# First transfers regrouped, feed-forward norm summed by one product of ones, samples stored in two halves: one decoder layer on one Trainium2 core

## The chip, the core and the metric

The kernel runs on one core of a Trainium2 chip. The core has five instruction streams that run side by side and wait for each other by semaphores: TensorE (PE, products and transposes; its weight loads are shown apart as PEld), VectorE (DVE), ScalarE (ACT), GpSimd (POOL) and SyncE (SP). SP and ACT also issue the transfers; each has a queue of its own, and both queues share the same 16 DMA engines. The metric is the time of one execution in microseconds (us); less is better.

## What is computed

One layer of a decoder and a last norm, in fp32, for 256 new tokens of one prompt and 8 x 8 new tokens of eight samples: N = 320 tokens of D = 2048 numbers.

```python
h = rms_norm(x, norm1)
z = h @ w_in                                  # 2048 x 5120: u, q, f, i, g
pool_out, pool_new = pool_mix(u, cache_pool)  # trailing means over 2/4/8/16 tokens, a map per group
o, S_new = hgrn2_recurrence(q, 1 - forget(f), i, log(forget(f)), state_hgrn)   # 8 heads of 128
x = x + concat(pool_out, norm(o) * silu(g)) @ w_o
h2 = rms_norm(x, norm2)
x = x + (silu(h2 @ w_gate) * (h2 @ w_up)) @ w_down      # inner width 5632
return rms_norm(x, norm_f), pool_new, S_new
# pool_new: the last 15 rows of (cached rows, new rows) of u, for the prompt and for each sample
```

## The kernel before, in words

Everything is kept with features on the 128 partitions and the 320 tokens along the free side. A fp32 product is made as three faster ones: each weight and each activation is split into a rounded part (`_hi`) and a rest (`_lo`), and PE adds hi x hi, hi x lo and lo x hi. ACT makes the hi parts (`split_hi`, `first_piece`), DVE the lo parts (`split_lo`, `first_piece`). A *unit* is one block of 128 output columns: 16 k-tiles (11 in the down projection) of three products each, 128x128 weights against 128x320 activations. Units alternate between two weight slots, and SP loads the weights of a later unit as soon as its slot is split. The order of every stream is written out by hand; loops (`Fori`) run over pairs of units.

*Start.* The first two units are made together, k-tile by k-tile, while the tokens still arrive. The tokens (`xt`, three blocks of rows: prompt 0, prompt 1, samples) and the weights of these two units come in four quarters of four k-tiles each. For each k-tile, PE transposes the three token blocks into one of four PSUM banks (`x_transposes`, L461 and L462; products at L492 to L494), ACT writes `a_hi` (L841), ACT (even k) or DVE (odd k) copies the tile into the residual `x1` (L843, L1234), DVE writes `a_lo` (L1238). The weights' hi and lo parts are made a quarter at a time (L834, L1226). `x_transposes(k + 3)` stands ahead of the products of tile k. Ahead of all this PE runs products of ones (`keep_busy`, L467), two and then four of them, whose result is not used.

*Pool states.* For each of four channel groups, four PE transposes (L522, L523) turn the last 15 rows of all samples and of the prompt back to rows, ACT copies them, and ACT's queue stores 480 KB and 60 KB.

*Second norm.* POOL adds up squares of the residual; in the middle of the first gate unit three small products with a column of 1/D (`token_stats`, L441) give a mean per token; ACT and DVE make 1/sqrt with one Newton step of four instructions; DVE spreads it to diagonals, and in the second unit three products with ones (`to_all`, L447 to L450) copy it to all partitions.

*End.* In the last down projection (16 units) DVE adds the residual to each unit's result (`x2`), ACT scales it, PE transposes it behind the next unit (`y_tiles`, L763: two prompt blocks and the 64 sample tokens), ACT copies it to `yt`. POOL adds up the squares of all tiles but the last. Behind the last unit PE sums those (`column_means`, L784 and L779), then the squares of the last tile, which DVE has made meanwhile (L1616). Then follow sqrt, reciprocal, Newton step, the scaling of `yt` on DVE (L1630) and ACT (L1147) and six stores, four on SP's queue and two on ACT's:

```python
Y_DVE = ((0, slice(0, 512)), (0, slice(512, 1024)), (2, slice(0, D)), (1, slice(0, 1024)))
Y_ACT = ((0, slice(1024, D)), (1, slice(1024, D)))
```

Of the kernel before, what the change touches and what calls it, by code (L numbers as in the profile page):

```python
# [26 lines left out]
P = 128  # L27
# [3 lines left out]
QD = D // 4  # L31
# [64 lines left out]
def hybrid_kernel(nc, x_prompt, x_sample, cache_pool, state_hgrn, lb_param, norm1, w_in, w_pool, pool_scale,  # L96
# [12 lines left out]
    with ctx:  # L109
# [11 lines left out]
        def sem(name):  # L121
# [27 lines left out]
        wp, cache_t, st_s, st_p = passing([  # L149
            ("wp", [P, NG, 2, GC], F32), ("cache_t", [NB * CACHE, PW], F32),  # L150
            ("st_s", [NB * CACHE, PW], F32), ("st_p", [CACHE, PW], F32)])
# [6 lines left out]
            ("x2", [P, 2, N], F32), ("x2g", [P, 2, N], F32)])  # L158
        with ExitStack() as st:
# [14 lines left out]
            ("tails", [P, 2, NB * CACHE + CACHE], F32)])  # L174
# [19 lines left out]
        def pcol(name, i):  # L194
# [12 lines left out]
        x_loaded = [[sem(f"x_loaded{quarter}{i}") for i in range(3)] for quarter in range(4)]  # L207
        w_first = [sem(f"w_first{quarter}") for quarter in range(4)]
# [7 lines left out]
        xt_t, xres_act, ahi_ready, alo_ready = (  # L216
            sem(n) for n in ("xt_t", "xres_act", "ahi_ready", "alo_ready"))
# [18 lines left out]
        gate_act, hid_ready, hid_hi, hid_lo = (  # L236
            sem(n) for n in ("gate_act", "hid_ready", "hid_hi", "hid_lo"))
# [18 lines left out]
        def first_raw(quarter):  # L256

            both = raw[:, :, :].rearrange("p s x -> p (s x)")[:, 2 * quarter * QD:2 * (quarter + 1) * QD]
            return both.rearrange("p (k u c) -> p k u c", u=2, c=P)

        def side_by_side(w, quarter):
            return w[:, :, quarter * QD:(quarter + 1) * QD].rearrange("p u (k c) -> p k u c", c=P)

        QUARTERS = ((0, 4), (4, 8), (8, 12), (12, 16))
# [3 lines left out]
        Y_DVE = ((0, slice(0, 512)), (0, slice(512, 1024)), (2, slice(0, D)), (1, slice(0, 1024)))  # L268
# [64 lines left out]
        def load_x(eng, quarter, i):  # L333

            cols = slice(quarter * QD, (quarter + 1) * QD)
            rows, src = (P, x_prompt[0, i * P:(i + 1) * P, cols]) if i < 2 else (NS, x_sample.rearrange("b t d -> (b t) d")[:, cols])
            eng.dma_start(xt[0:rows, i, cols], src).then_inc(x_loaded[quarter][i], 16)


        def first_weights(eng, quarter):  # L340

            k0, k1 = QUARTERS[quarter]
            eng.dma_start(raw[:, :, :].rearrange("p s x -> p (s x)").rearrange("p (k c) -> p k c", c=2 * P)[:, k0:k1, :],
                          win_v[:, k0:k1, 0:2 * P]).then_inc(w_first[quarter], 16)

        @block.sync
        def _(sp):
# [17 lines left out]
            sp.wait_ge(first_lo, 2)  # L365
            sp.dma_start(raw[:, 0, :].rearrange("p (k c) -> p k c", c=P), win_v[:, :, 2 * P:3 * P]).then_inc(w2_loaded, 16)
            sp.dma_start(cache_t[:, :], cache_pool[0].rearrange("b t c -> (b t) c")).then_inc(cache_loaded, 16)
            sp.wait_ge(first_lo, 4)
# [20 lines left out]
            for i, (t, cols) in enumerate(Y_DVE):  # L389
                dst = y_prompt[0, t * P:(t + 1) * P, cols] if t < 2 else y_sample.rearrange("b t d -> (b t) d")[:, cols]  # L390
                sp.wait_ge(y_scaled_v, i + 1)
                sp.dma_start(dst, yt[0:(P if t < 2 else NS), t, cols]).then_inc(out_done, 16)
# [3 lines left out]
            sp.wait_ge(out_done, 16 * (2 + len(Y_DVE) + len(Y_ACT)))  # L396
# [3 lines left out]
        def _(pe):  # L400
# [36 lines left out]
            def token_stats(out_bank, parts, which, signal):  # L437

                for i, (t0, t1) in enumerate(((0, P), (P, TP), (TP, N))):
                    for src in parts:  # L440
                        last = pe.matmul(out_bank[0:t1 - t0, i:i + 1], src[:, t0:t1], meanc[:, which:which + 1],  # L441
# [1328 lines left out]
```

## Time and profile before

| what | value |
|---|---|
| timed runs | median 1422.78 us of 3 (1422.42 to 1422.89) |
| profiled execution | 1423.26 us, of which the span of the core's instructions is 1421.5 us |
| PE busy | 1400.6 us, 99% of the span |
| DVE, ACT, POOL busy | 777.9, 569.5, 220.7 us |
| moved by DMA | 214.50 MB, mean 151 GB/s |
| PE's share of the chain that ended last | 98% |

The span leaves out 1.8 us of the profiled execution. "Busy" is the sum of an engine's instructions; PE's overlap in its pipeline, so the distance from one start to the next tells its pace, not the length of one. The chain that ended last is followed back from the last instruction: what stands on it set the end.

### The profile page before, as it was taken

How to read it: one execution, taken by the hardware profiler on the slowest of the kernel's cores; microseconds unless marked ns; L12 is line 12 of the kernel's file. 1: busy time of each engine (PE TensorE's matmuls, PEld its weight loads, DVE VectorE, ACT ScalarE, POOL GpSimd, SP SyncE). 2: the span in 40 equal slices, each digit the busy share in tenths (PEclk: the TensorE clock that was granted, in tenths of full speed). 3: DMA queues.
4: the chain of work that ended last, by engine and by line, in shares of the span. 5: the costliest groups of instructions: out<-in, count | busy, mean ns of one | idle time of the engine just before them, and what ended most of it. 6: DMA issues, size and time to landing. Idle time of an engine off the chain costs nothing.

```text
span 1421.5 us, 28076 instructions
## 1 busy us (share of the span) xinstructions
PE 1400.6 (99%) x10256; PEld 1386.4 (98%) x10256; DVE 777.9 (55%) x1202; ACT 569.5 (40%) x924; POOL 220.7 (16%) x329
## 2 busy tenths in 40 slices
PE   8999999999999999999999999999999999999996
PEld 6999999999999999999999999999999999999996
DVE  5668888887755544444444444444444444444443
ACT  5545555555533333333333333333333333333343
POOL 0255555555322100000000000000000000000131
PEclk9999999999999999999999999999999999999998
DMA  8545565555555555545655555565554565554453
GB/s 237 167 135 156 161 168 160 149 149 153 161 148 148 148 148 148 148 130 145 172 146 148 148 138 143 148 166 158 143 157 119 151 175 153 149 148 138 123 142 115
DMA packets 408217, 214.50 MB, mean 151 GB/s; under 512 B 4205, under 2 KB 405821, under 8 KB 408124
## 3 DMA queue, kind: packets, MB, share of 16 engines
q1 hardware_dynamic: 388775, 202.01, 52.1%
q10 hardware_dynamic: 19413, 12.10, 2.9%
q8 instruction: 18, 0.29, 0.1%
q14 instruction: 11, 0.09, 0.0%
HBM read 206.20 MB, written 7.89 MB: 151 GB/s over the span
## 4 chain that ended last, share of the span: by engine, by line
PE 98%; DMA 1%; issue 0%; DVE 0%; ACTq 0%; DVEq 0%; ACT 0%
PE bank L416 31%; PE bank L418 30%; PE bank L417 30%; DMA xt<-in_x_sample 1%; PE bank L533 1%; PE bank L657 0%; PE bank L492 0%; PE bank L763 0%; PE bank L493 0%; PE bank L494 0%; PE bank L699 0%; PE bank L632 0%; PE bank L701 0%; PE bank L700 0%; PE bank L590 0%
## 5 line engine op out<-in xcount | busy, mean ns | idle before, releaser
L416 PE MATMUL bank<-a_hi,w_hi 128*128 128x320 f32 x2016 | 626.4, 311 | 2.8 <-issue 2.8
L418 PE MATMUL bank<-a_hi,w_lo 128*128 128x320 f32 x2016 | 623.0, 309 | 0.0
L417 PE MATMUL bank<-a_lo,w_hi 128*128 128x320 f32 x2016 | 622.8, 309 | 0.0
L1170 DVE TENSOR_TENSOR w_lo<-w_raw,w_hi 128x1024 fp32r<-128x1024 f32 (+1 forms) x412 | 459.0, 1154 | 133.9 <-ACT w_hi L807 132.6
L807 ACT ACTIVATE w_hi<-w_raw 128x1024 fp32r<-128x1024 f32 (+1 forms) x412 | 383.5, 968 | 159.4 <-PE bank L418 138.3
L416 PEld LDWEIGHTS bank<-a_hi,w_hi 128*128 128x128 f32 x2016 | 378.5, 188 | 4.2 <-issue 3.4
L417 PEld LDWEIGHTS bank<-a_lo,w_hi 128*128 128x128 f32 x2016 | 378.5, 188 | 0.7
L418 PEld LDWEIGHTS bank<-a_hi,w_lo 128*128 128x128 f32 x2016 | 378.4, 188 | 0.0
L416 PE MATMUL bank<-h_hi,w_hi 128*128 128x320 f32 x704 | 218.5, 310 | 0.0
L418 PE MATMUL bank<-h_hi,w_lo 128*128 128x320 f32 x704 | 217.4, 309 | 0.0
L417 PE MATMUL bank<-h_lo,w_hi 128*128 128x320 f32 x704 | 217.3, 309 | 0.0
L1741 POOL TENSOR_TENSOR sq<-x 128x320 f32<-128x320 f32 x15 | 10.8, 721 | 903.0 <-DVE x L1590 903.0
L417 PEld LDWEIGHTS bank<-h_lo,w_hi 128*128 128x128 f32 x704 | 132.3, 188 | 0.0
L416 PEld LDWEIGHTS bank<-h_hi,w_hi 128*128 128x128 f32 x704 | 132.3, 188 | 0.0
L418 PEld LDWEIGHTS bank<-h_hi,w_lo 128*128 128x128 f32 x704 | 132.3, 188 | 0.0
L1068 ACT ACTIVATE h_hi<-hid 128x320 f32 (+1 forms) x44 | 20.8, 472 | 238.2 <-DVE hid L1558 238.2
L1064 ACT ACTIVATE sg<-zg 128x320 f32<-128x320 f32 x44 | 20.8, 473 | 176.1 <-DVE zg L1179 176.1
L1592 DVE TENSOR_TENSOR x_res<-x_res,bank 128x320 f32 (+1 forms) x48 | 23.4, 488 | 121.0 <-PE bank L418 121.0
L1179 DVE TENSOR_TENSOR zu<-bank,rms_bc 128x320 f32<-128x320 f32 x44 | 21.6, 492 | 120.1 <-PE bank L418 120.1
L1179 DVE TENSOR_TENSOR zg<-bank,rms_bc 128x320 f32<-128x320 f32 x44 | 21.6, 492 | 85.0 <-PE bank L418 85.0
L1698 POOL TENSOR_TENSOR kp<-kp,t 128x64 f32<-128x64 f32 x96 | 42.7, 464 | 4.2
L1190 DVE TENSOR_TENSOR h_lo<-hid,h_hi 128x320 f32 (+1 forms) x44 | 21.7, 492 | 32.1 <-ACT h_hi L1068 32.1
(262 smaller groups left out, 1214.4 us busy)
## 6 DMA issues: line engine op xcount, KB each, us to landing
w_raw<-in_w_gate SPq DMA_DIRECT2D x44, 1024.0 KB, 5.6
w_raw<-in_w_up SPq DMA_DIRECT2D x44, 1024.0 KB, 5.6
w_raw<-in_w_down SPq DMA_DIRECT2D x64, 704.0 KB, 4.8
w_raw<-in_w_in SPq DMA_DIRECT2D x38, 1024.0 KB, 5.8
w_raw<-in_w_o SPq DMA_DIRECT2D x16, 1024.0 KB, 6.1
s<-in_state_hgrn ACTq DMA_DIRECT2D x8, 512.0 KB, 4.3
out<-sn ACTq DMA_DIRECT2D x8, 512.0 KB, 5.3
xt<-in_x_prompt SPq DMA_DIRECT2D x6, 256.0 KB, 9.0
```

Of the source, the lines that this page charges most:

```text
L416: pe.matmul(out, whi[:, par_, cols], r_hi, start=(k == 0), stop=False)
L417: pe.matmul(out, whi[:, par_, cols], r_lo, start=False, stop=False)
L418: last = pe.matmul(out, wlo[:, par_, cols], r_hi, start=False, stop=(k == last_k))
L533: last = pe.matmul(bk[:, 0:N], wp[:, g, kc, ct * P:(ct + 1) * P], pooled[:, kc, :], start=(kc == 0), stop=(kc == 1))
L807: act.activation(whi[:, par_, k0 * P:k1 * P], raw[:, par_, k0 * P:k1 * P], ACT.Copy)\
L1064: act.activation(sg[:, :], zg[:, :], ACT.Silu).then_inc(gate_act, 1)
L1068: act.activation(h_hi[:, j, :], hid[:, :], ACT.Copy).then_inc(hid_hi, 1)
L1170: dve.tensor_tensor(wlo[:, par_, cols], raw[:, par_, cols], whi[:, par_, cols].bitcast(F32), SUB)\
L1179: return dve.tensor_tensor(out, zb[par_][:, 0:N], rbc[:, :], MUL)
L1190: return dve.tensor_tensor(out_lo, src, out_hi.bitcast(F32), SUB)
L1592: dve.tensor_tensor(x1[:, j, :], x1[:, j, :], zb[par_][:, 0:N], ADD).then_inc(unit_read, 1)
L1698: last = pool.tensor_tensor(firsts, firsts, tl[l][:, c * m:(c + 1) * m, 2:3].to_broadcast([P, m, 2 ** l]), MUL)
```

## The change

The diff, cut to its core (PE, SP and ACT code for the start; the three other places).

```diff
+        CHUNKS = ((0, 2), (2, 4), (4, 8), (8, 12), (12, 16))
+        BEHIND = (1, 3, 7, 11)
+        X_ACT = tuple(range(2, KD, 2))
+        X_DVE = (0,) + tuple(range(1, KD, 2))
...
-        Y_DVE = ((0, slice(0, 512)), (0, slice(512, 1024)), (2, slice(0, D)), (1, slice(0, 1024)))
+        Y_DVE = ((0, slice(0, 512)), (0, slice(512, 1024)), (2, slice(0, HD)), (1, slice(0, 1024)))
...
+        def store_samples(eng, half):
+            eng.dma_start(y_sample.rearrange("b t d -> (b t) d")[:, half * HD:(half + 1) * HD],
+                          yt[half * NS:(half + 1) * NS, 2, 0:HD]).then_inc(out_done, 16)
...
-            for quarter in range(4):
-                load_x(sp, quarter, 0)
-                if quarter >= 2:
-                    load_x(sp, quarter, 1)
-                if quarter != 1:
-                    first_weights(sp, quarter)
+            for chunk in range(5):
+                if chunk >= 2:
+                    first_weights(sp, chunk)
+                load_x(sp, chunk, 0)
+                if chunk >= 2:
+                    load_x(sp, chunk, 1)
+                    load_x(sp, chunk, 2)
+                else:
+                    first_weights(sp, chunk)
...
+            sp.dma_start(pool_sample[0, :, 0:CACHE - TS, :], cache_pool[0, :, TS:CACHE, :]).then_inc(out_done, 16)
...
-            keep_busy(4)
+            keep_busy(1)
...
-            for k in range(AHEAD):
+            for k in range(2):
                 x_transposes(k)
             for k in range(KD):
-                if k + AHEAD < KD:
-                    x_transposes(k + AHEAD)
...
+                for ahead in ((2, 3) if k == 0 else (k + AHEAD,)):
+                    if ahead < KD:
+                        x_transposes(ahead)
...
-                    pe.transpose(TK[0:NB * CACHE, c * P:(c + 1) * P], tails[:, c, 0:NB * CACHE], ident)
-                    last = pe.transpose(TK[0:CACHE, TP + c * P:TP + (c + 1) * P], tails[:, c, NB * CACHE:], ident)
+                    last = pe.transpose(TK[0:NS + CACHE, c * P:(c + 1) * P], tails[:, c, :], ident)
...
-                token_stats(TV, (acc,), 0, stat_mm)
-
-            def rms_second_all():
-                pe.wait_ge(rms_diag, 2)
-                to_all(TK, rms_bcast)
+                pe.matmul(TV[:, 0:N], ones[:, :], acc[:, :], start=True, stop=True).then_inc(stat_mm, 1)
...
-                    pe.wait_ge(x2_acc, KD - 1)
-                    for bk in (TV, OT):
-                        pe.matmul(bk[:, 2:3], acc[:, N - P:N], meanc[:, 0:1], start=True, stop=True)
-                    column_means(TV, acc, y_early)
+                    def early_means():
+                        pe.wait_ge(x2_acc, KD - 1)
+                        column_means(TV, acc, y_early)
+                    unit(nd + KD - 2, 0, h_rhs, HALF_D, between=(None, y_tiles(KD - 3, 1, 1)))
+                    unit(nd + KD - 1, 1, h_rhs, HALF_D, between=(early_means, y_tiles(KD - 2, 0, 1)))
                     pe.wait_ge(last_sq, 1)
                     column_means(OT, sq, stat_mm)
...
-                step(dve.tensor_tensor(tmp, y, y, MUL))
+                step(dve.scalar_tensor_tensor(out=tmp, in0=y, scalar=-0.5, in1=y, op0=MUL, op1=MUL))
                 step(dve.tensor_tensor(tmp, tmp, mean, MUL))
-                step(dve.tensor_scalar(tmp, tmp, -0.5, 1.5, MUL, ADD))
-                step(dve.tensor_tensor(y, y, tmp, MUL))
+                step(dve.scalar_tensor_tensor(out=y, in0=tmp, scalar=1.5, in1=y, op0=ADD, op1=MUL))
```

- The first tokens and weights come in five chunks: two of 2 k-tiles, three of 4. In the last three the weights stand ahead of the tokens, and all of them are on SP's queue. DVE makes residual copies (0 and the odd tiles) behind `a_lo`, the last two behind the first lo piece of the next unit; ACT moves one of its square sums (`square(0, 1)`) out of the loop.
- Only the 8 new rows of each sample's pool state are transposed and stored; the 7 old ones go from DRAM to DRAM, on SP's queue ahead of the head loop's loads. ACT waits for this transfer too ahead of that loop.
- The values' transposes of each head stand behind the scores instead of ahead.
- For the second norm one product of ones adds the squares up on all partitions at once; sqrt, reciprocal and Newton step then work on 128x320 numbers.
- The sample tokens of tiles j and j + 8 lie side by side in one 128x128 block, transposed once behind the later of them: eight `y_tiles` have two transposes, eight have three. Samples are scaled as 128x1024 and stored as two 256 KB transfers, one on SP's queue, one on ACT's between its two others.

SP's queue at the start of the program, before: one row is one or more transfers in order (`xt` tokens, `w_raw` weights).

```order
L356 DMA cst<-in_consts 128x128
L337 DMA xt<-in_x_prompt 128x512
L343 DMA w_raw<-in_w_in 128x4x256
L337 DMA xt<-in_x_prompt 128x512 x3
L343 DMA w_raw<-in_w_in 128x4x256
L337 DMA xt<-in_x_prompt 128x512 x2
L343 DMA w_raw<-in_w_in 128x4x256
```

The same place of SP's queue in the changed kernel:

```order
L366 DMA cst<-in_consts 128x128
L342 DMA xt<-in_x_prompt 128x256
L353 DMA w_raw<-in_w_in 128x2x256
L342 DMA xt<-in_x_prompt 128x256
L353 DMA w_raw<-in_w_in 128x2x256
L353 DMA w_raw<-in_w_in 128x4x256
L342 DMA xt<-in_x_prompt 128x512 x2
L342 DMA xt<-in_x_sample 64x512
```

The first transfers are half as large, and the sample tokens of the later chunks now stand on this queue.

PE behind the last products of the program, before (`h` products, then transposes of `x2g`, then the column means):

```order
L418 MATMUL bank<-h_hi,w_lo 128x320
...
L763 MATMUL bank<-cst,x2g 128x128 x2
L763 MATMUL bank<-cst,x2g 64x128
...
L784 MATMUL bank<-mean_cols,acc 128x1 x2
L779 MATMUL bank<-mean_cols,acc 128x1 x2
L779 MATMUL bank<-mean_cols,acc 64x1
L779 MATMUL bank<-mean_cols,sq 128x1 x2
L779 MATMUL bank<-mean_cols,sq 64x1
```

The same place of PE in the changed kernel, from the middle of the last unit:

```order
L797 MATMUL bank<-mean_cols,acc 128x1 x2
L799 MATMUL bank<-mean_cols,acc 64x1 x2
L432 MATMUL bank<-h_hi,w_hi 128x320
...
L434 MATMUL bank<-h_hi,w_lo 128x320
L770 MATMUL bank<-cst,x2g 128x128 x2
L772 MATMUL bank<-cst,yt 128x128
L797 MATMUL bank<-mean_cols,sq 128x1 x2
L799 MATMUL bank<-mean_cols,sq 64x1 x2
```

The sum over `acc` has moved ahead of the unit's last nine products, the two extra products of L784 are gone, and both sums have one product more.

## Rows read from the trace of the kernel before

**Rows 1.** The page, the chain that ended last (4): shares of the span by engine.

```profile
PE 98%; DMA 1%; issue 0%; DVE 0%; ACTq 0%; DVEq 0%; ACT 0%
```

**Rows 2.** Windows at the start: busy us by engine, granted PE clock, DMA share, GB/s.

```profile
14.00:15.00 1.00, 0.00 (x0) 0.00 (x0) 0.00 (x0) 0.51 (x1) 0.00 (x0) 0.57 1.07 241
...
20.00:21.00 1.00, 1.00 (x6) 0.96 (x5) 1.00 (x2) 0.23 (x2) 0.00 (x0) 0.52 1.13 303
```

**Rows 3.** Timeline at the start: start us, duration, engine, line, [idle before it <- releaser].

```profile
4.53 3.70 PE L467 MATMUL bank<-ones_mat 128*128 128x512 f32 x8
...
9.49 1.06 ACT L834 ACTIVATE w_hi<-w_raw 128x1024 fp32r<-128x1024 f32 x1 [1.92 <-DMA w_raw<-in_w_in]
...
9.78 0.41 PE L461 MATMUL bank<-cst,xt 128*128 128x128 f32 x2 [1.55 <-DMA xt<-in_x_sample]
...
10.45 0.51 ACT L841 ACTIVATE a_hi<-bank,par 128x320 fp32r<-128x320 f32 x1
...
11.80 0.55 DVE L1238 SCALAR_TENSOR_TENSOR a_lo<-x_res,par,a_hi 128x320 fp32r<-128x320 f32 x1
...
15.57 1.23 DVE L1226 TENSOR_TENSOR w_lo<-w_raw,w_hi 128x1024 fp32r<-128x1024 f32 x1 [2.37 <-ACT w_hi L834]
15.60 0.66 PE L461 MATMUL bank<-cst,xt 128*128 128x128 f32 x2 [2.04 <-DMA xt<-in_x_sample]
...
35.26 0.39 PE L416 MATMUL bank<-a_hi,w_hi 128*128 128x320 f32 x1
```

**Rows 4.** DMA queues from 0 to 5, 7, 11 us: packets, MB, share (q1 SP, q10 ACT).

```profile
q1 hardware_dynamic: 285, 0.33, 42.7%
q10 hardware_dynamic: 130, 0.20, 10.5%
...
q1 hardware_dynamic: 792, 0.86, 54.3%
...
q1 hardware_dynamic: 1226, 1.59, 56.9%
q10 hardware_dynamic: 598, 0.87, 25.2%
```

**Rows 5.** Chain that ended last, in order of time: start us, us, what.

```profile
18.71 0.27 PE bank L492
...
22.22 0.15 PE bank L492
...
23.43 0.15 PE bank L492
...
54.74 0.11 PE bank L522
...
59.13 2.16 PE bank L533 x8
...
475.31 0.54 PE bank L441 x6
...
480.45 0.22 PE bank L447 x2
```

**Rows 6.** Timeline at the end, columns as in rows 3.

```profile
1403.64 0.88 POOL L1743 TENSOR_TENSOR acc<-acc,sq 128x320 f32<-128x320 f32 x1
...
1407.96 0.49 DVE L1616 TENSOR_TENSOR sq<-x 128x320 f32<-128x320 f32 x1
...
1408.65 0.81 PE L779 MATMUL bank<-mean_cols,sq 128*128 128x1 f32 x6
...
1410.41 0.16 DVE L1257 TENSOR_TENSOR stat<-stat 128x3 f32<-128x3 f32 x1
1410.61 0.17 DVE L1258 TENSOR_SCALAR stat<-stat 128x3 f32<-128x3 f32 x1
```

**Rows 7.** DMA queues from 1416 to 1417, then from 1418 to 1419 us, as in rows 4.

```profile
q1 hardware_dynamic: 16, 0.13, 64.6%
...
q10 hardware_dynamic: 84, 0.34, 85.5%
```

More of the change, by code:

```diff
@@ L206, in hybrid_kernel @@
                              "cache_loaded", "s0_loaded"))
-        x_loaded = [[sem(f"x_loaded{quarter}{i}") for i in range(3)] for quarter in range(4)]
-        w_first = [sem(f"w_first{quarter}") for quarter in range(4)]
+        x_loaded = [[sem(f"x_loaded{chunk}{i}") for i in range(3)] for chunk in range(5)]
+        w_first = [sem(f"w_first{chunk}") for chunk in range(5)]
         first_hi, first_lo, w2_loaded, w3_loaded, x_pad = (
@@ L435, in h_rhs @@
                 return h_hi[:, k, :], h_lo[:, k, :]
[L437 to L441, printed above, removed]
-                                         start=src is parts[0], stop=src is parts[-1])
-                last.then_inc(signal, 1)
             def to_all(out_bank, signal):
@@ L486, in _ @@
                 cols = slice(k * P, (k + 1) * P)
-                if k % 4 == 0:
-                    pe.wait_ge(first_hi, k // 4 + 1)
-                    pe.wait_ge(first_lo, k // 4 + 1)
+                for chunk in range(5):
+                    if k == CHUNKS[chunk][0]:
+                        pe.wait_ge(first_hi, chunk + 1)
+                        pe.wait_ge(first_lo, chunk + 1)
                 for u in range(2):
@@ L761, in go @@
                         bk = (SA, SB)[par_]
-                        for i, (t0, t1) in enumerate(((0, P), (P, TP), (TP, N))):
-                            last = pe.transpose(bk[0:t1 - t0, i * P:(i + 1) * P], x2g[:, par_, t0:t1], ident)
+                        for i in range(2):
+                            last = pe.transpose(bk[:, i * P:(i + 1) * P], x2g[:, par_, i * P:(i + 1) * P], ident)
+                        if half:
+                            last = pe.transpose(bk[:, TP:TP + P], sample_pair(j, 1), ident)
                         last.then_inc(y_tr, 1)
@@ L773, in ffn, with down_pair @@
+                def down_pair(j, half_of):
                     for k in range(2):
                         unit(nd + 2 * j + k, k, h_rhs, HALF_D,
-                             between=(None, y_tiles(2 * j + k - 1, 1 - k) if final else None))
+                             between=(None, y_tiles(2 * j + k - 1, 1 - k, half_of[k]) if final else None))
+                if final:
+                    with pe.Fori(2, KD // 4) as j:
+                        down_pair(j, (0, 0))
+                    down_pair(KD // 4, (0, 1))
+                    for j in range(KD // 4 + 1, KD // 2 - 1):
+                        down_pair(j, (1, 1))
+                else:
+                    with pe.Fori(1, KD // 2) as j:
+                        down_pair(j, (0, 0))
@@ L776, in ffn @@
                 if final:
                     def column_means(out_bank, src, signal):
-                        for i, (t0, t1) in enumerate(((0, P), (P, TP), (TP, N))):
-                            last = pe.matmul(out_bank[0:t1 - t0, i:i + 1], src[:, t0:t1], meanc[:, 0:1],
-                                             start=True, stop=True)
+                        for i in range(2):
+                            pe.matmul(out_bank[:, i:i + 1], src[:, i * P:(i + 1) * P], meanc[:, 0:1], start=True, stop=True)
@@ L810, in _ @@
             load_params(act, PARAMS[:1], norm1_loaded)
-            for quarter in range(4):
-                if quarter < 2:
-                    load_x(act, quarter, 1)
-                if quarter == 1:
-                    first_weights(act, 1)
-                load_x(act, quarter, 2)
+            for chunk in range(2):
+                load_x(act, chunk, 1)
+                load_x(act, chunk, 2)
             act.wait_ge(fill_done, 3)
@@ L824, in square @@
                 rows, at = (P if i < 2 else NS), 2 * i + half
-                for quarter in range(2 * half, 2 * half + 2):
-                    act.wait_ge(x_loaded[quarter][i], 16)
+                for chunk in ((0, 1, 2), (3, 4))[half]:
+                    act.wait_ge(x_loaded[chunk][i], 16)
                 after(act, ss_ready, squares[0])
```

231 lines of the change are left out of this document (123 added, 108 removed).

## Prediction

> **What bounds the kernel now.** I read the chain that ended last first. PE holds 98% of it [rows 1], so a change counts only where it shortens PE's stream, or the two ends at which PE waits. No other engine has a share that shows, and the 1% of DMA lies at the start, so the middle changes by PE's own instructions alone. The ends are the start, up to 35.26 us, when the third unit begins [rows 3], and the tail behind the last product.
>
> At the start, look at three idle times in a row. PE ends its products of ones at 8.2 us (4.53 + 3.70) and stands 1.55 us until the first sample tokens land; after the first products it stands 2.04 us until 15.60 for the second quarter's sample tokens [rows 3]. In that second wait the granted clock falls (0.57 on average over 14 to 15 us), and it is still at 0.5 until 20.96 us (0.52 over 20 to 21) [rows 2]: 1.2 instead of 2.4 GHz. One product then takes 0.27 us instead of 0.15; a k-tile, six products and three transposes, takes 1.21 us at full clock (22.22 to 23.43); three transposes are 0.33 of it, so a product is 0.147, and at half clock the tile is 6 x 0.27 + 0.66 = 2.28 [rows 5]. So the start is bound by landings until 15.6 us, and by the clock for five more.
>
> **The start, step by step.** The landings first. Before, the last pieces of the first quarter (weights at position 832 KB on SP's queue, sample tokens at 392 KB on ACT's) are used at 9.49 and 9.78 us [rows 3]; SP's queue had moved 0.86 MB by 7 us [rows 4], so a landing trails its place in the queue by about 2.5 us. In the changed kernel the first chunk ends at 448 KB and 200 KB. SP's queue had moved 0.33 MB at 5 us and 0.86 at 7, so 0.46 MB at 5.5; ACT's 0.20 MB at 5.0 [rows 4]. With 2.5 us: weights at 8.0, tokens at 7.5. The second chunk ends exactly where the first quarter did: 9.5 and 9.7. The third ends at 2376 KB of both queues (2.43 MB), moved at 11.0 us (1.59 + 0.87) [rows 4]: 13.4. The last two, 1.18 MB each at 241 to 303 GB/s [rows 2], land near 17.5 and 21.5.
>
> Now the engines. PE's products of ones are a quarter of eight instructions in 3.70 us [rows 3]: 0.9 us, over at 5.5. PE then has nothing until 7.5 and little until 9.7. Before, the clock fell in a wait of this kind, so I let it fall here, near 7, and come back once PE has worked without a gap for some time; before, it came back 5.4 us after the work resumed at 15.6. From 9.8 on PE has work without a gap at half clock. I put the return at 14.1, a little under before's 5.4 us, because the transposes from 7.5 on are work too.
> - ACT: weights of chunk 0 are half of 1.06, 8.0 to 8.5; `a_hi` 0.51, to 9.05. DVE: `w_lo`, half of 1.23, to 9.2; `a_lo` 0.55, to 9.75 [rows 3].
> - PE: tile 0, six products at 0.27 [rows 5], 9.8 to 11.4; transposes of tiles 2 and 3 to 12.7; tile 1 to 14.3. Tile 4's tokens are there (13.4), and so are those of tile 8, wanted at 19.1, and of tile 12, at 24.0.
> - Full clock: transposes of tile 4 and tiles 2 to 13, twelve times 1.21, to 28.8; tiles 14 and 15 have no transposes behind them, 2 x 0.88 (six products at 0.147): 30.6. A transpose of parameters, 0.15: the third unit starts at 30.7.
>
> That is 35.26 - 30.7 = 4.5 us earlier. No wait of the later units takes it back as far as I can see: the third unit's weights wait for DVE's third lo piece, due near 15 us; behind the chunks (21.5) their 1 MB lands near 26, and they are wanted at 30. Bounds: if the clock never falls, tiles 0 and 1 save 2 x 0.72 us and the start is bound by tile 4's tokens, about 1 us better; if the first chunk lands no earlier than before's first quarter, tile 0 starts 1.6 us later, but tile 1 then runs at full clock already (0.88 instead of 1.62): 1 us worse.
>
> **The middle.** Every transpose taken out of PE's stream is 0.11 us [rows 5]. Pool states: two fewer in each of four groups, 8 x 0.11 = 0.88. Sample tokens of the end: one fewer in eight of sixteen tiles, 0.88. Second norm: out go six instructions in 0.54 and three products of ones, 0.22 each for the first two (0.66 with the third at the same price); in comes one fp32 product over 320 columns, two instructions, and eight of that form take 2.16, so 0.54 [rows 5]: 0.66 saved. Together -2.4 us. It is no less, since nothing fills a PE slot here but PE; it could be more only if the removed wait on `rms_diag` had stood, and PE shows no idle there.
>
> At nothing I cost what lies beside PE's units of 7 us (48 products at 0.147). The 320-wide sqrt, reciprocal and Newton step stand on ACT and DVE in front of the gate's readout; no row shows a 320-wide reciprocal; at the price of `a_lo` (0.55) the chain adds some 2 us, at eight times that some 6; the third unit, which needs the bank, comes a whole unit of 7 us later, and the copy and the diagonals that stood in this chain are gone. If that cover is gone, PE waits 2 to 3 us. The move of the values' transposes swaps two pieces of PE work of the same length. A DRAM to DRAM transfer is not in this trace; it stands on SP's queue ahead of the head loop's 32 loads, with these queued behind it, and ACT, with its head loop queued behind, asks for it only four units of 7 us later; for 224 KB at even 0.03 MB a microsecond that is enough.
>
> **The tail.** `column_means(acc)` moves into PE's last unit. Before, it ran while DVE made `x2` and its squares; now it stands ahead of nine products. Eight instructions at 0.54/6 = 0.09 [rows 5]: +0.72. Its new wait does not stand: POOL is done at 1404.5, and the products end half a microsecond (`x2`) ahead of 1407.96, so the nine begin near 1406.1 [rows 6]; only they are queued behind. Behind the unit: before, the squares were ready at 1408.45 but PE began at 1408.65 [rows 6]: -0.13. One more product, two instructions: +0.18. One Newton instruction less, 1410.41 to 1410.61 [rows 6]: -0.20. Net +0.57.
>
> The stores: at 1416 to 1417 SP's queue moves the 64 sample rows in 16 packets, 0.13 MB in 64.6% of the engines' time, which is 0.20 MB a microsecond; at 1418 ACT's packets make 0.34 MB in 85.5%, 0.40 [rows 7]. The 512 KB of samples cost 2.6 us at the first price, 1.3 at the second. In two halves from both halves of the partitions, with rows as short as ACT's, they are nearest to the second price: -1.3, bounds 0 and -1.3. ACT now issues its last store some 0.4 us later, behind its half of the samples; the queues are full then, so nothing. Tail: -0.7.
>
> The Trainium skill speaks against this one: "DMA: Bandwidth & Descriptors", section "Rules for kernel authors", says that two transfers to disjoint partition halves are not worth splitting, since they run on the same 16 engines, one after the other in effect. By that rule the store saves nothing and the tail is 0.6 us longer than before; the 0.20 beside 0.40 MB a microsecond is not what it would lead one to expect, and it says nothing of 64 rows alone.
>
> **Sum.** 4.5 + 2.4 + 0.7 = 7.6 us. The profiled execution took 1423.26, 1.8 us of it outside the span and 0.5 above the median; so 1415.7 for a like execution, and **1415.2** for the median of 1422.78.
>
> **Rivals.** A difference of 0.2%, 2.85 us, is what can be told from none here.
> - *The clock stays at half as long as before, until 21 us.* For it: PE now does a quarter of the products of ones and idles from 5.5 on. Against: from 9.8 on it has no gap. From 14.1 to 21 PE does 3.0 tiles instead of 5.7, 2.7 x 1.21 = 3.2 us lost: 1418.4. Chance 0.12.
> - *The feed falls short.* Transposes now stand behind a tile's products, so two tiles (2.4 us) lie between them and their use, not three. Where a weight piece stands between, ACT needs 1.06, then DVE 1.23 and 0.55 [rows 3], 2.84: 0.4 us short, three times, and ACT's square sum at tile 8 about once more: 2 us, 1417.2. Chance 0.12.
> - *The halved store gains nothing.* 1416.5; chance 0.08 on its own.
> - *The regrouping does not do what it says:* all chunks land as the quarters did, the clock falls and returns as before. Only the middle and the tail are left, -3.1, of which the feed eats some: 1420.5, no change. Chance 0.05.
> - *Slower:* the clock stays at half through the whole first stage, because PE's gaps come earlier and each half-clock tile also waits for tokens. Each tile costs 1.07 more; the gain of 7.6 is gone 7.1 tiles of 2.28 beyond 14.1, so if half clock lasts past some 30 us. Through all fourteen it is 15.0 us more: 1430.2. Against: before, it returned while PE was in the same mixture of work. Chance 0.04.
>
> **Chances.** The forecast has 0.59, its own range 1413.5 to 1417. Faster by over 0.2% (below 1419.9) are the forecast and the first three rivals, 0.91; within 0.2% the fourth, 0.05; slower 0.04. From 1412.8 (clock never low, full store gain, a little more) to 1419 the range holds the forecast and those three, and leaves out some 0.15 with their edges.
>
> **What would show it.** The first products near 9.8 instead of 12.45 us and the third unit near 30.7; a granted clock of 0.5 that is over by 15 us; no idle PE at tiles 4, 8 and 12; two transposes instead of four, and one product of ones in two instructions; `column_means` ahead of nine products; stores without a stretch at half rate. I am wrong if the granted clock stays at 0.5 past 21, if PE waits on `a_lo` or `w_lo` in most tiles, or on the wide Newton step in the gate's third unit.

## The result and the profile after

| | before | changed |
|---|---|---|
| timed runs | median 1422.84 us of 4 (1422.42 to 1423.27) | median 1411.65 us of 4 (1411.44 to 1412.65) |
| profiled execution | 1423.26 us, span 1421.5 | 1412.65 us, span 1410.9 |

The ratio is 0.9923, with a 95% interval of 0.9906 to 0.9940: 11.2 us faster, where 7.6 were forecast, and 1.15 us below the range. The profiled execution of the changed kernel is the slowest of its four, so the two profiles differ by 10.6 us only.

The chain that ended last, by engine:

```profile
PE 95%; issue 1%; DVE 1%; DMA 1%; POOL 1%; ACT 0%; DVEq 0%; POOLq 0%; ACTq 0%
```

PE still holds it [rows 1]. The start, in the windows of [rows 2] and one in which PE waits:

```profile
11.00:12.00 1.00, 0.00 (x0) 0.00 (x0) 1.00 (x4) 0.86 (x1) 0.00 (x0) 1.00 1.09 286
14.00:15.00 1.00, 1.00 (x10) 0.99 (x9) 0.74 (x3) 0.43 (x1) 0.00 (x0) 1.00 1.08 223
20.00:21.00 1.00, 1.00 (x10) 1.00 (x9) 0.99 (x3) 0.78 (x2) 0.00 (x0) 1.00 1.12 298
```

and the timeline there, columns as in [rows 3]:

```profile
4.99 1.53 PE L479 MATMUL bank<-ones_mat 128*128 128x512 f32 x2
...
5.61 0.63 ACT L852 ACTIVATE w_hi<-w_raw 128x512 fp32r<-128x512 f32 x1 [0.64 <-DMA w_raw<-in_w_in]
...
8.16 0.38 PE L503 MATMUL bank<-a_hi,w_hi 128*128 128x320 f32 x1 [0.99 <-DVE a_lo L1266]
...
12.13 0.41 PE L473 MATMUL bank<-cst,xt 128*128 128x128 f32 x2 [1.32 <-DVE x_res L1256]
...
24.59 1.06 ACT L828 ACTIVATE w_hi<-w_raw 128x1024 fp32r<-128x1024 f32 x1 [0.51 <-DMA w_raw<-in_w_in]
...
27.19 0.39 PE L503 MATMUL bank<-a_hi,w_hi 128*128 128x320 f32 x1 [0.39 <-DVE a_lo L1266]
...
29.05 0.39 PE L432 MATMUL bank<-a_hi,w_hi 128*128 128x320 f32 x1
```

The granted clock is 1.00 in every window, in 11 to 12 us too, where PE does nothing. The first chunk's weights are in use at 5.61 us, the first transposes of tokens begin at 6.35, the first products at 8.16. PE waits for tile 4's tokens until 12.13 (the row names DVE's copy, which PE also waits for; the later executions below name the tokens themselves). A last wait, 0.39 us before 27.19, comes from ACT: it stands at `hi_piece` behind tile 13 until the third unit's weights land at 24.59, with `a_hi` of tile 14 queued behind it. SP's and ACT's queues up to 7 us, as in [rows 4]:

```profile
q1 hardware_dynamic: 1102, 0.98, 52.1%
q10 hardware_dynamic: 469, 0.39, 16.7%
```

The second norm in the timeline of PE, first of before, then of the changed kernel. What an inserted piece costs is read from starts: from the last product ahead of it to the second product behind it, less 0.147 us for each of the two products that start in between (the first of them is itself delayed):

```profile
475.01 0.31 PE L418 MATMUL bank<-a_hi,w_lo 128*128 128x320 f32 x1
475.15 0.71 PE L441 MATMUL bank<-mean_cols,acc 128*128 128x1 f32 x6
475.79 0.42 PE L416 MATMUL bank<-a_hi,w_hi 128*128 128x320 f32 x1
476.04 0.31 PE L417 MATMUL bank<-a_lo,w_hi 128*128 128x320 f32 x1
...
480.14 0.31 PE L418 MATMUL bank<-a_hi,w_lo 128*128 128x320 f32 x1
480.29 0.38 PE L447 MATMUL bank<-dg,ones_mat 128*128 128x128 f32 x2
...
480.82 0.43 PE L450 MATMUL bank<-dg,ones_mat 64*128 64x64 f32 x2
481.19 0.41 PE L416 MATMUL bank<-a_hi,w_hi 128*128 128x320 f32 x1
481.44 0.31 PE L417 MATMUL bank<-a_lo,w_hi 128*128 128x320 f32 x1
```

```profile
465.92 0.31 PE L434 MATMUL bank<-a_hi,w_lo 128*128 128x320 f32 x1
466.07 0.70 PE L747 MATMUL bank<-acc,ones_mat 128*128 128x320 f32 x2
466.36 0.55 PE L432 MATMUL bank<-a_hi,w_hi 128*128 128x320 f32 x1
466.75 0.31 PE L433 MATMUL bank<-a_lo,w_hi 128*128 128x320 f32 x1
```

Before, 476.04 - 475.01 - 0.29 = 0.74 and 481.44 - 480.14 - 0.29 = 1.01 us; now 0.54. The products of the units from 100 us to the second norm, which lie around the eight heads, in the view that groups instructions (the last column is the idle time ahead of them; "issue" is idle time in which the engine waited for nothing that the profile shows), first of before, then of the changed kernel:

```profile
L416 PE MATMUL bank<-a_hi,w_hi 128*128 128x320 f32 x484 | 151.5, 313 | 2.8 <-issue 2.8
```

```profile
L432 PE MATMUL bank<-a_hi,w_hi 128*128 128x320 f32 x488 | 153.1, 314 | 0.0
```

An idle time of 2.8 us, which stood in the profile of before and which the prediction passed over, is gone. The end of the changed kernel, columns as in [rows 6], and its queues from 1404 to 1406 us:

```profile
1394.79 0.50 PE L797 MATMUL bank<-mean_cols,acc 128*128 128x1 f32 x4
1395.22 0.28 PE L799 MATMUL bank<-mean_cols,acc 128*64 128x1 f32 x4
...
1397.59 0.49 DVE L1646 TENSOR_TENSOR sq<-x 128x320 f32<-128x320 f32 x1
1398.13 0.61 PE L797 MATMUL bank<-mean_cols,sq 128*128 128x1 f32 x4 [0.78 <-DVE sq L1646]
...
1400.30 1.15 ACT L1170 ACTIVATE yt<-yt,stat 128x1024 f32<-128x1024 f32 x1 [0.28 <-DVE stat L1290]
```

```profile
q1 hardware_dynamic: 79, 0.26, 55.9%
q10 hardware_dynamic: 95, 0.32, 47.7%
```

From the first scaling of `yt` to the end it is 1410.9 - 1400.30 = 10.6 us; before it was 1421.5 - 1411.01 = 10.5. While the halves of the samples are under way, both queues together move 0.29 MB a microsecond.

### The profile page after: what moved, and what is told of

Read it like the earlier page. It is cut to its first block, busy times and chain, and to the rows that moved or that the text cites. A ratio compares the mean times of both kernels' runs of the same rounds, so it can differ in the third digit from the quotient of the medians.

```text
span 1410.9 us, 27960 instructions
## 1 busy us (share of the span) xinstructions
PE 1394.0 (99%) x10224; PEld 1379.8 (98%) x10224; DVE 776.5 (55%) x1190; ACT 570.4 (40%) x926; POOL 219.4 (16%) x329
## 4 chain that ended last, share of the span: by engine, by line
PE 95%; issue 1%; DVE 1%; DMA 1%; POOL 1%; ACT 0%; DVEq 0%; POOLq 0%; ACTq 0%
PE bank L432 30%; PE bank L433 30%; PE bank L434 30%; DMA w_raw<-in_w_in 1%; PE bank L546 0%; POOL kp L1727 0%; PE bank L671 0%; PE bank L479 0%; PE bank L713 0%; PE bank L715 0%; PE bank L714 0%; PE bank L646 0%; PE bank L599 0%; PE bank L655 0%; PE bank L770 0%
## 5 line engine op out<-in xcount | busy, mean ns | idle before, releaser
L1727 POOL TENSOR_TENSOR kp<-kp,t 128x64 f32<-128x64 f32 x96 | 47.9, 518 | 4.2
```

The source lines that it names most:

```text
L1727: last = pool.tensor_tensor(firsts, firsts, tl[l][:, c * m:(c + 1) * m, 2:3].to_broadcast([P, m, 2 ** l]), MUL)
```

## Where the time went, and the experiments

The program falls into five legs, each read from the timeline: to the third unit; on to the first pool product; on to the second norm's first product; on to the first scaling of `yt`; and from there to the end of the span (the tail). All in us; the last column is the median of the timed runs and, behind it, the ratio to the kernel before on the same chip with its 95% interval. The forecast's row has the start in full and, behind it, what each leg was to change.

| kernel | third unit | to pool | to norm | to scaling | tail | median, ratio |
|---|---|---|---|---|---|---|
| before | 35.26 | 23.71 | 416.18 | 935.86 | 10.49 | 1422.84 |
| forecast | 30.7 | -0.44 | -0.44 | -0.97 | -1.3 | 1415.2 |
| changed | 29.05 | 23.28 | 413.74 | 934.23 | 10.60 | 1411.65, 0.9923 (0.9906 to 0.9940) |
| e1 | 28.62 | 23.26 | 415.63 | 934.31 | 10.38 | 1414.26, 0.9943 (0.9930 to 0.9957) |
| e2 | 34.40 | 23.70 | 413.56 | 935.86 | 10.48 | 1419.84, 0.9980 (0.9971 to 0.9989) |
| s1 | 33.21 | 23.27 | 413.23 | 934.23 | 10.36 | 1416.00, 0.9952 (0.9939 to 0.9966) |
| s3 | 29.92 | 23.27 | 413.15 | 934.24 | 10.22 | 1413.71, 0.9936 (0.9922 to 0.9950) |
| c0 | 29.87 | 23.27 | 413.62 | 934.24 | 10.30 | 1413.00, 0.9928 (0.9914 to 0.9942) |
| b1 | 29.35 | 23.26 | 413.19 | 933.48 | 10.42 | 1411.46, 0.9920 (0.9906 to 0.9933) |
| e6 | 29.42 | 23.26 | 416.93 | 934.24 | 10.45 | 1415.94, 0.9949 (0.9935 to 0.9962) |
| e7 | 28.98 | 23.27 | 413.17 | 934.24 | 18.94 | 1421.23, 0.9986 (0.9977 to 0.9995) |
| e3 | 28.35 | 23.27 | 413.16 | 934.24 | 10.68 | 1412.33, 0.9926 (0.9913 to 0.9940) |
| s4 | 30.11 | 23.28 | 413.26 | 934.23 | 10.52 | 1412.56, 0.9928 (0.9914 to 0.9941) |
| b2 | 29.25 | 23.28 | 413.22 | 933.62 | 8.93 | 1410.09, 0.9911 (0.9896 to 0.9926) |
| e10 | 29.18 | 23.26 | 413.33 | 933.62 | 10.31 | 1411.70, 0.9922 (0.9908 to 0.9935) |

A leg that an edit doesn't touch repeats within 0.1 us on the way to the pool and to the scaling, 0.6 in the heads and 1.5 at the start (where it hangs on when the third chunk and the third unit's weights land). The 0.6 of the heads have a source: in the changed kernel and in c0 PE waits once, 0.5 us, for POOL (`vm`), in the others not. The legs therefore tell more than the totals: the unedited kernel's median on the second chip is 1.35 us higher than on the first.

### The heads: e1, e2, e6

e1, the values' transposes put back ahead of the scores:

```diff
                 sample_thrice(TK, k_rep).then_inc(k_tr, 1)
+                pe.wait_ge(unit_read, n)
+                pe.wait_ge(v_thrice, r + 1)
+                pe.transpose(TV[:, 0:P], vv[:, 0:P], ident)
+                pe.transpose(TV[:, P:TP], vv[:, P:TP], ident)
+                sample_thrice(TV, v_rep).then_inc(v_tr, 1)
                 pe.wait_ge(mp_lo_s, HEADS)
```

and the same five lines taken out behind the scores. e2 does the opposite in the kernel before. e6 puts them ahead of the last score group alone:

```diff
+                pe.transpose(TV[:, 0:P], vv[:, 0:P], ident)
...
                 for l in range(4):
                     last = level(SB, l * P, l)
```

> The changed kernel with the values' transposes put back ahead of the scores in each of the 8 heads, nothing else. Theory: in the kernel before, the first product behind the narrow score products started about 0.25 us late in each head, and the values' transposes between them take this gap away; put back, 8 x 0.25 = 2.0 us return: 1413.6 us instead of 1411.6, with the product of the second norm at about 468.2 us instead of 466.2 and all before the heads unmoved. Rival: the move only swaps two pieces of PE work of one length and the 2 us have another source: 1411.6 us.

> The kernel before with this one move alone, the values' transposes behind the scores. Theory: 8 gaps of 0.25 us go, 1420.8 us instead of 1422.8. Rival: 1422.8 us, because the move pays only together with other parts of the change, or not at all.

> The changed kernel with the values' transposes ahead of the last group of scores, so that 32 narrow products stand last before the unit in each head. Theory: it is narrow products last before the unit that make its first product late, 0.25 us in each of 8 heads: from the first pool product to the second norm 415.6 us as with the transposes ahead of all scores (413.2 to 413.7 in the changed kernel), 1413.8 us. Rival: what counts is that PE does not wait for the values ahead of its first scores: 413.5 us as in the changed kernel, 1411.6 us.

The same row of e1, and of e2:

```profile
L432 PE MATMUL bank<-a_hi,w_hi 128*128 128x320 f32 x485 | 152.1, 314 | 2.8 <-issue 2.6 <-DVE zf L1205 0.2
```

```profile
L416 PE MATMUL bank<-a_hi,w_hi 128*128 128x320 f32 x496 | 155.2, 313 | 0.0
```

The idle time follows the move in both kernels, and the leg of the heads with it: 415.63 in e1 against 413.15 to 413.74 in the changed order, and 413.56 in e2 against 416.18. The second head shows where, in the changed kernel and then in e1 (`km`: scores of 32 columns; `vv`: the first of the values' four transposes):

```profile
145.67 0.43 PE L599 MATMUL bank<-qr,km 128*32 128x32 f32 x30
146.03 0.33 PE L633 MATMUL bank<-cst,vv 128*128 128x128 f32 x1
...
146.68 0.38 PE L432 MATMUL bank<-a_hi,w_hi 128*128 128x320 f32 x1
```

```profile
145.34 0.43 PE L604 MATMUL bank<-qr,km 128*32 128x32 f32 x30
146.23 0.39 PE L432 MATMUL bank<-a_hi,w_hi 128*128 128x320 f32 x1 [0.46 <-issue]
```

Behind the start of the last thirty scores a transpose comes after 0.36 us, the unit only after 0.89. From the keys' transposes to the unit's first product the eight heads together take 19.44 us before and 19.42 in e1, 17.02 in the changed kernel and 16.93 in e2: the move alone is worth 2.4 to 2.5 us, 0.3 in a head. e6 goes against its rival: there the values come before the last 32 score products, the same way takes 20.77 us, and the leg is longer still, 416.93. So what counts is what stands last before the unit: behind 32-column products PE idles ahead of its first product, behind 128-wide transposes no idle time is recorded (though in the second head the unit still stands 0.37 us behind the start of the last two transposes, in the first 0.13). That e6 lies 1.3 us above its theory's 415.6 was not foreseen; PE there goes from narrow to wide products twice in a head, which may be why, but was not tested apart.

### The start: s1, s3, s4, and the clock

s1 makes the first two chunks as large as the quarters of before:

```diff
-        CHUNKS = ((0, 2), (2, 4), (4, 8), (8, 12), (12, 16))
-        BEHIND = (1, 3, 7, 11)
+        CHUNKS = ((0, 4), (4, 8), (8, 10), (10, 12), (12, 16))
+        BEHIND = (3, 7, 9, 11)
```

(with the two waits that count chunks adapted). s3 puts `x_transposes(k + AHEAD)` back ahead of the products of tile k. s4 issues the last three chunks' tokens ahead of their weights:

```diff
-                if chunk >= 2:
-                    first_weights(sp, chunk)
                 load_x(sp, chunk, 0)
                 if chunk >= 2:
                     load_x(sp, chunk, 1)
                     load_x(sp, chunk, 2)
-                else:
-                    first_weights(sp, chunk)
+                first_weights(sp, chunk)
```

> The changed kernel with its first two chunks as large as the first two quarters of before (4 k-tiles each; then 2, 2 and 4). Theory A, the size of the first chunk decides when it lands and the wait behind it decides the clock: first products near 12.4 us as before, granted clock at 0.5 for some microseconds, third unit at 34 to 35 us instead of 29.05: 1417 us. Rival B, the size decides the landing only and the clock stays at 1.00: third unit near 33 us, 1415 us. Rival C, small first chunks are worth nothing and the gain at the start has another source: third unit at 29, 1411.6 us.

> The changed kernel with the transposes of tile k + 3 ahead of the products of tile k again, as in the kernel before. Theory: tile 4's transposes then wait for their tokens (about 12.1 us) with the products of tile 1 behind them, some 1.3 us of PE work: third unit at 30.3 instead of 29.05, 1412.9 us, and if the longer wait brings the clock to half, 2 to 4 us more (1415 to 1417). Rival: the order is worth nothing, since products and transposes only swap places: 1411.6 us.

> The changed kernel with the tokens ahead of the weights in the last three chunks, as in the kernel before. The third chunk's tokens, for which PE waits until 12.1 to 12.8 us, then come 512 KB earlier on SP's queue, about 1.5 us. Theory: the transposes of tile 4 begin near 11 us without a wait of PE, but the weights of that chunk land near 12.5 us, and behind them stand ACT's 1.06 and DVE's 1.23 us, so the products of tile 4 begin at 14.9 us or later instead of about 14.8: nothing gained, or up to 1 us lost, third unit at 29 to 30 us. Rival: the tokens are what binds and the weights are in time: third unit at 27.5 to 28 us, 1 us faster than the changed kernel.

The start of s1 in the timeline, and two of its windows (columns as in [rows 2]):

```profile
9.28 1.06 ACT L852 ACTIVATE w_hi<-w_raw 128x1024 fp32r<-128x1024 f32 x1 [3.90 <-DMA w_raw<-in_w_in]
...
9.72 0.41 PE L473 MATMUL bank<-cst,xt 128*128 128x128 f32 x2 [2.72 <-DMA xt<-in_x_sample]
...
12.23 0.60 PE L503 MATMUL bank<-a_hi,w_hi 128*128 128x320 f32 x1 [1.44 <-DVE a_lo L1266]
```

```profile
11.00:12.00 1.00, 0.00 (x0) 0.00 (x0) 1.00 (x2) 0.35 (x1) 0.00 (x0) 0.50 1.10 310
...
17.00:18.00 1.00, 1.00 (x9) 1.00 (x8) 1.00 (x2) 0.59 (x3) 0.00 (x0) 0.98 1.06 370
```

With four k-tiles in the first chunk the weights are in use at 9.28 instead of 5.61 us, PE waits 2.72 us, the granted clock falls at 10.2 us, half a microsecond after the work has resumed and ahead of the second wait (1.44), it stays at 0.5 to 17 us, and the third unit begins 3.1 to 4.9 us later than in the kernels with small first chunks. Theory A's mechanism holds, though its time was too long (33.21 us and 1416.0, where it had 34 to 35 and 1417): most of the gain at the start is the size of the first chunks, by landing and clock together; the two were not separated. In the three kernels with four k-tiles first (before, e2, s1) the clock fell, in the eleven with two it did not. What is left between s1 (33.21) and the start of before (35.26, in e2 34.40) was not taken apart further. In s3 PE waits longer than in the changed kernel, and yet the granted clock is 1.00 throughout:

```profile
8.73 0.41 PE L473 MATMUL bank<-cst,xt 128*128 128x128 f32 x2 [1.78 <-DMA xt<-in_x_sample]
...
12.74 0.41 PE L473 MATMUL bank<-cst,xt 128*128 128x128 f32 x2 [2.29 <-DMA xt<-in_x_sample]
```

From tile 4's transposes to the third unit s3 takes 29.92 - 12.74 = 17.2 us, where the changed order without the last wait takes 16.3 (e1, e3, e7) to 16.7 (e6, b1, b2, e10), and c0, with 0.56 us of that wait, 17.1: the order is worth 0.5 to 0.9 us there, not 1.3, and the totals can't tell it. In s4 the products gain nothing, as its theory said:

```profile
11.03 0.41 PE L470 MATMUL bank<-cst,xt 128*128 128x128 f32 x2 [0.20 <-DMA xt<-in_x_sample]
14.90 0.38 PE L500 MATMUL bank<-a_hi,w_hi 128*128 128x320 f32 x1 [0.94 <-DVE a_lo L1263]
28.25 0.38 PE L500 MATMUL bank<-a_hi,w_hi 128*128 128x320 f32 x1 [1.36 <-DVE a_lo L1263]
```

The transposes come 1.1 us earlier and tile 4's products do not (14.90; in the changed kernel 14.82): the wait moves from the tokens to the pieces made from the weights. That the third unit, 30.11, is the latest of those with small first chunks is another wait, the 1.36 us at 28.25: as in the changed kernel (0.39) ACT stands at `hi_piece` for the third unit's weights, which here are in use at 25.65 instead of 24.59. Whether the new order delays them was not tested.

### Two terms that were to cost something: c0, b1

c0 is the changed kernel, unedited. b1:

```diff
-                    unit(nd + KD - 1, 1, h_rhs, HALF_D, between=(early_means, y_tiles(KD - 2, 0, 1)))
+                    unit(nd + KD - 1, 1, h_rhs, HALF_D, between=(None, y_tiles(KD - 2, 0, 1)))
+                    early_means()
...
-                if k == 13:
+                if k == 14:
                     act.wait_ge(w2_loaded, 16)
```

> The changed kernel itself, unedited, so that the others of this call have it beside them on the same chip. 1411.6 us on the first chip; the four profiles so far have the tail (first scaling of yt to the end) at 10.2 to 10.6 us, the third unit at 29.05 or, where ACT's piece for that unit is not in the way, 28.6.

> The changed kernel with two edits that lie far apart: the early column means behind the last unit again, and ACT's first piece of the third unit's weights one tile later, behind tile 14. Theory: the means cost about 0.55 us ahead of nine products and nothing behind them, where DVE makes the squares, so the way from the second norm's product to the first scaling of yt, 934.2 us in the changed kernel, is 933.7; and the third unit, 29.05 us where ACT stood in front of that piece, begins at 28.6. Together 1 us: 1410.6. Rival: the means only change places with PE's wait behind the unit, and the third unit waits for the later piece instead: 1411.6 or more.

The leg to the scaling is 933.48 instead of 934.23, so `early_means` in the last unit cost 0.75 us. The third unit missed its 28.6: it begins at 29.35, with tile 4's tokens at 12.65 us. At the start, c0 shows the wait near 28 us again, 0.56 us, and b1 none:

```profile
12.77 0.41 PE L473 MATMUL bank<-cst,xt 128*128 128x128 f32 x2 [2.04 <-DMA xt<-in_x_sample]
28.00 0.39 PE L503 MATMUL bank<-a_hi,w_hi 128*128 128x320 f32 x1 [0.56 <-DVE a_lo L1266]
```

e1, e3, e6 and e7 have no such wait with ACT's piece at its old place, so this wait comes and goes with the landing of the third unit's weights; that b1 lacks it shows that the edit does no harm, and not that it is needed. Median of b1 1411.46 against 1413.00 of c0 on the same chip.

### The stores: e3, e7, b2, e10

e3 moves the second half of the samples to SP's queue, behind the first. e7 keeps the layout and stores all samples by one transfer whose destination is written as [2 halves, 64 tokens, 1024]:

```diff
+            both = y_sample.rearrange("b t d -> (b t) d")
+            eng.dma_start(bass.AP(both.tensor, both.offset, [[HD, 2], [D, NS], [1, HD]]),
+                          yt[:, 2, 0:HD]).then_inc(out_done, 16)
```

b2 (with b1's two edits) puts the two column halves of token t on partitions 2t and 2t + 1, so that one plain transfer of 128 rows does; DVE makes the sample tokens' squares side by side for the means (`twice`):

```diff
-                    act.activation(sample_pair(j, half)[:, half * NS:(half + 1) * NS], x2[:, par_, TP:N], ACT.Copy,
+                    act.activation(sample_pair(j, half).rearrange("p (t h) -> p t h", h=2)[:, :, half], x2[:, par_, TP:N], ACT.Copy,
...
+            eng.dma_start(y_sample.rearrange("b t (h c) -> (b t h) c", h=2), yt[:, 2, 0:HD]).then_inc(out_done, 16)
...
+                        last = pe.matmul(out_bank[:, 2:3], twice[:, 0:P], meanc[:, 0:1], start=True, stop=True)
```

e10 is b2 with that transfer in two again, 64 partitions on each queue:

```diff
+            eng.dma_start(y_sample.rearrange("b t (h c) -> (b t h) c", h=2)[half * NS:(half + 1) * NS, :],
+                          yt[half * NS:(half + 1) * NS, 2, 0:HD]).then_inc(out_done, 16)
```

> The changed kernel with both 64-partition halves of the samples on SP's queue, one behind the other, and ACT with its two prompt stores only. Theory: what a half costs is that it comes from 64 partitions, and two queues let a half run beside other transfers, which hides part of it; on one queue the two halves take 0.25 MB / 0.20 MB a microsecond each unless ACT's store fills the engines beside them: tail (first scaling of yt to the end) 10.4 to 11 us, against 10.2 to 10.6 in six profiles of the changed order. Rival: the second queue is what the halved store gains by: tail 11.5 us or more, some 1.3 us slower.

> The changed kernel with the sample tokens stored by one transfer from all 128 partitions on SP's queue instead of two of 64 partitions on two queues. Theory: transfers from 64 partitions move at half the rate whichever half it is (0.20 MB a microsecond alone, and 0.3 in all while two run beside others), so from 128 partitions the 512 KB cost 1.3 us instead of 2: tail 9.6 to 9.9 us instead of 10.4, 1411.0 us. Rival: the rate depends on what they write or on the queues, not on the partitions: tail 10.4 us or, with one queue for four of the six stores, longer.

> The kernel with the later means and the later piece (1411.5 us, tail 10.41) and the samples laid out so that token t of the two column halves stands on partitions 2t and 2t + 1: one 512 KB transfer from all 128 partitions in 4 KB rows, spread over all engines, on SP's queue. DVE makes the squares of the sample tokens twice, side by side, for it. Theory: the price of the samples is that they come from 64 partitions; from 128 they move at 0.40 MB a microsecond as the prompt's rows do: 0.6 to 1.3 us off the tail, 9.2 to 9.8, and 1410.4 us; the extra DVE work takes 0.15 back ahead of the first scaling. Rival: the tail is bound by something else (start-up of a transfer, the last store's end): tail 10.4 and 1411.6 us.

> The last kernel with its samples stored again by two transfers of 64 partitions each, the first on SP's queue and the second on ACT's between its two others, as in the changed kernel; the rows of the output are now contiguous in each half. It tells whether the 1.5 us that the whole transfer took off the tail (8.93 instead of 10.4 us) come from the partitions or from where the rows lie in the output. Theory: from the partitions, a transfer out of 64 of them moves its packets at a lower rate: tail back at 10.2 to 10.6 us, 1411.6 us. Rival: from the contiguous rows: tail 8.9 to 9.1 us, 1410.1 us.

The window from 1404 to 1405 us (us, PE clock, DMA share, GB/s), in which e3 and e10 move least, of e3, then e10, then b2:

```profile
1404.00:1405.00 1.00, 0.50 0.83 209
```

```profile
1404.00:1405.00 1.00, 0.50 0.90 238
```

```profile
1404.00:1405.00 1.00, 0.50 1.01 397
```

With halves of the samples under way the engines are nearly as busy and move little more than half as much, on one queue (209) or on two (238), with the output's rows contiguous (e10) or not. In e3 the queues show which packets are slow, ACT's from the prompt's 128 partitions or SP's from 64:

```profile
q10 hardware_dynamic: 38, 0.16, 41.8%
q1 hardware_dynamic: 25, 0.05, 41.6%
```

The same share of the engines' time moves a third as much from 64. With the samples on 128 partitions, in b2, all goes at 397, the tail is 8.93 us instead of 10.2 to 10.7, and the program 1410.09 us (1409.98 to 1410.27) against 1411.70 (1411.32 to 1411.96) of e10: the partitions are the cause. The size of a transfer is not: the first two prompt stores have 256 KB too, from 128 partitions, and from 1401 to 1402.5 us, with only prompt stores under way, e10 moves 377 to 430 GB/s. In e3 the tail is 10.68, as its theory said; the second queue is not what the halves gain by. e7 missed for another reason. From 1412 to 1416 us nothing else is left, and SP's queue shows:

```profile
q1 hardware_dynamic: 51, 0.21, 12.7%
```

That is 52 GB/s, and 12.7% of sixteen engines is two engines, and two is the outermost count of that destination; the transfer ends 8 us late. "DMA: Bandwidth & Descriptors" of the Trainium skill, section "Rules for kernel authors", says just that: the slowest dimension's count limits how many engines a transfer is given. The trace agrees.

b2 beats both kernels, and no run here was faster.

## Why the prediction missed

The direction and the chance of "faster" were right; the range was not: four sizes were off. Three made the kernel faster than forecast, by some 4.2 us together; the fourth, the stores, took 1.4 back, so that luck made the miss smaller than its parts.

- **"The move of the values' transposes swaps two pieces of PE work of the same length": wrong, and the costliest step.** It was priced at nothing and gave 2.4 us at the heads (19.44 - 17.02), 2.4 to 2.5 by e1 and e2. In the profiled execution a wait for POOL took 0.5 of it back: the leg of the heads lost 2.44, of which 0.44 are pool states. The row with 2.8 us of idle time by "issue" was there to be read in the profile of before; "PE shows no idle there" was said of `rms_diag`, and never asked of the heads.
- **"So I let it fall here, near 7": the clock did not fall.** The forecast start of 30.7 became 29.05. Its bound for a clock that never falls (about 1 us) was the right case, and the landing gave the rest: "a landing trails its place in the queue by about 2.5 us" was read from the 832 KB of a large first quarter, while the small chunk's weights were in use at 5.61 us, not 8.0, and its tokens at 6.35, not 7.5. So most of the gap from 5.5 to 7.5, in which the clock was to fall, was not there. s1 shows that both hang on the chunk's size: with four k-tiles the weights came at 9.28 and the clock did fall. That the third chunk's tokens would bind in this case was foreseen (13.4 us; 12.1 to 12.8 us measured).
- **The second norm was mis-sized:** -0.66 forecast, (0.74 + 1.01) - 0.54 = -1.21 measured. The prediction priced the old pieces by their time on the chain that ended last (0.54 and 0.66 us), which leaves out what they delay in the products beside them (0.74 and 1.01); the new one came out at its price, 0.54.
- **The stores: "nearest to the second price: -1.3": wrong.** Over the eight profiles with the changed order of stores and no edit to it or to its layout the tail is 10.2 to 10.6, mean 10.41 us; before 10.49. The halves gain 0.1 in the mean. The low rate came from the 64 partitions, not from the length of the rows. The rival had said so, by the Trainium skill's rule; the miss was to hold the 0.40 MB of 128-partition rows as the nearest row. "SBUF — State Buffer" of the Trainium skill, section "Can I just issue two DMAs to hit both halves?", says it more sharply: two transfers to the two halves gain 6% over one, and only one transfer over all 128 partitions reaches all ports. The rates of b2 and e10 agree (397 against 238 GB/s); the ports themselves no trace here shows.
- **Right:** the pool states (-0.43 in the leg to the pool, forecast -0.44; in the heads' leg they were not read by themselves); `early_means` ahead of nine products (+0.75 by b1, forecast +0.72); the wide Newton step and the DRAM to DRAM transfer hidden (no idle time of PE in the gate units or ahead of the head loop). The leg to the scaling lost 1.63: norm -1.21, sample transposes (forecast -0.88), means +0.75 and a shorter end (-0.34 from the last product to the scaling, 3.92 to 3.58 us; forecast -0.15) account for it within 0.1 us.

With these four set right as the profiled execution has them (start -1.65, heads -2.0, norm -0.55, stores +1.4) its forecast of 1415.7 becomes 1412.9 us; 1412.65 was measured, 1 us above the median of 1411.65. What stays open is why the first product is late behind narrow products: the trace shows only that PE waits there for nothing that it records. And what decides the clock was not settled: PE waited 1.55, 1.17 (a wait that the prediction did not name) and then 2.04 us before, with the fall 0.6 us into the last, 0.59, 1.17 and 2.30 us in e2, and 2.72 us in s1, and the clock fell; it waited 1.78 and 2.29 us in s3, and the clock did not.

## What to carry to other kernels

Look at small idle times by "issue" in loops that run many times before you call a swap free, and end a run of narrow products with wide work. Make the first chunk of a pipeline small: it lands sooner, and PE's clock may hang on it. Store from all 128 partitions in one transfer with the partitions outermost; halves on two queues do not replace that.

## What the runs showed of the hardware

- Behind 32-column products, the next unit's first product comes about 0.3 us later in each head than behind 128-wide transposes (from the keys' transposes to that product 19.42 us in e1 and 20.77 in e6, 17.02 in the changed kernel, for eight heads).
- PE idle for 2.29 us at the start left the granted clock at 2.4 GHz in s3; after 2.72 us in s1 it fell to 1.2 GHz, half a microsecond into the work that followed, for nearly 7 us.
- With the same share of the engines' time (41.6 and 41.8%) packets from 64 partitions moved 0.05 MB and packets from 128 partitions 0.16 MB in e3.
- A transfer of 512 KB whose destination has an outermost count of 2 ran on two of sixteen engines, at 52 GB/s, and made the tail 18.94 us.
